# Order of ScalarE's work in the second attention stage of a hybrid decoder layer: the exponential of the next unit ahead of the peer stream's work instead of behind it

## The diff under test

ACT's loop over the units is changed in one place. Before, ACT did in unit n: the copy of the transposed probabilities, its share of the peer stream up to `rows_until[n]` (diagonals, now and then a Gelu, a load of `x`, the end of a chunk), then the exponential of unit n + 1 and what belongs to the mixed output (square, root, copy). After, the share of the peer stream comes last in the unit. The set of instructions is the same, and the order on the other engines too. The first call of `attend` has no stream and stays as it was.

```diff
--- before.py
+++ after.py
@@ -1312,8 +1312,6 @@
             for n, (t, u, nb) in enumerate(ALL_UNITS):
                 act.wait_ge(p_turned, n + 1)
                 act.activation(probs_t[:, u % 2, 0:P * nb], turned[:, 0:P * nb], ACT.Copy).then_inc(p_t_ready, 1)
-                if stream is not None:
-                    stream.scalar(rows_until[n])
                 if n + 1 < len(ALL_UNITS):
                     softmax(n + 1)
                 if u == HEADS + 1:
@@ -1322,6 +1320,8 @@
                     root_mixed(t - 1)
                 if t > 0 and u == TURN_AT:
                     keep_mixed_t(t - 1)
+                if stream is not None:
+                    stream.scalar(rows_until[n])
             root_mixed(COUNT - 1)
             if stream is not None:
                 stream.scalar(until - TAIL // 2)
```

## The computation

```python
def reference(x, mem, ...):
    for l in range(DEPTH):
        proj = rms_norm(h, norm_mix[l]) @ w_in[l]
        ...
        o_mla = mla_attention(c_q, c_kv, k_rope, ...)
        o_dil = dilated_attention(dq.reshape(dshape), dk.reshape(dshape), dv.reshape(dshape))
        mixed = jnp.concatenate([rms_norm(o_mla, grp_norm_mla[l]), rms_norm(o_dil, grp_norm_dil[l])], axis=-1)
        h = h + mixed @ w_out[l]
        h = h + memory_attention(rms_norm(h, norm_mem_q[l]), rms_norm(mem, norm_mem_kv[l]), ...)
        h = h + peer_ffn(rms_norm(h, norm_ffn[l]), ...)
    return rms_norm(h, norm_final)

# in peer_ffn, for a chunk of 128 tokens (C tokens, 8 heads x 16 picks)
        u = u_tab[expert]
        a = jax.nn.gelu(jnp.einsum('cd,chkd->chk', xc, u).astype(jnp.float32), approximate=False)
        coeff = (g * a).astype(xc.dtype)
        return jnp.einsum('chk,chkd->cd', coeff, v_tab[expert])
```

## Baseline

| | us |
|---|---|
| time, median of 3 (lowest to highest) | 3830.76 (3823.41 to 3831.14) |
| the profiled execution: its time, its span | 3823.41, 3821.6 |
| PE, DVE, ACT, POOL busy in the span | 2960.3, 2483.2, 1299.2, 1413.9 |
| PE matmuls of `v` rows in the attention stage (L503, a_acc) | 190.2 |
| ACT's copies of transposed probabilities (L1314), whole kernel | 83.3 |

### Profiler output for the unedited kernel

How to read it: one execution, slowest core, us unless ns; L and a number is a source line. 1 busy time by engine, 2 the same in 40 slices (tenths; PEclk the granted TensorE clock), 3 DMA queues, 4 the chain that set the end, 5 groups by cost and what they waited for, 6 DMA issues and landing times.

```text
span 3821.6 us, 34961 instructions
## 1 busy us (share of the span) xinstructions
PE 2960.3 (77%) x8920; PEld 1529.5 (40%) x8920; DVE 2483.2 (65%) x5699; ACT 1299.2 (34%) x3333; POOL 1413.9 (37%) x1367
## 2 busy tenths in 40 slices
PE   8797967984887499989779787777878787765665
PEld 6645523331444255545444343333333333322222
DVE  0311217786777377667527878877887887788765
ACT  1212311221111144434334534544443444344333
POOL 0000003443576366657523333333333333333332
PEclk9898878997898699999889999999989999999999
DMA  7835145777998999999899999999999999999998
GB/s 289 274 134 198 56 204 188 241 266 257 352 339 323 327 367 341 352 332 347 331 357 350 402 410 415 414 407 421 402 406 420 416 413 396 421 411 413 419 414 351
DMA packets 274454, 1297.10 MB, mean 339 GB/s; under 512 B 27888, under 2 KB 63088, under 8 KB 180464
## 3 DMA queue, kind: packets, MB, share of 16 engines
q0 software_dynamic: 195120, 1073.83, 71.8%
q1 hardware_dynamic: 74384, 203.74, 14.3%
q10 hardware_dynamic: 4752, 17.30, 1.2%
HBM read 1231.07 MB, written 63.70 MB: 339 GB/s over the span
## 4 chain that ended last, share of the span: by engine, by line
DMA 31%; issue 8%; DVE 4%; PE 4%; ACT 3%; POOL 0%; POOLq 0%; DVEq 0%; SPq 0%; ACTq 0%
DMA s_ring<-peer_uv,s_expert 17%; DMA e_more_slots<-peer_uv,s_expert 10%; PE e_acc L503 3%; PE e_product L1860 1%; DVE e_part L427 1%; DMA e_more_slots<-peer_v,s_expert 1%; DMA next_h<-e_h 1%; DMA e_h<-norm_ffn_row 1%; DMA s_scratch<-norm_final_row 1%; DVE s_ring L394 1%; ACT L341 0%; ACT s_diagonal L324 0%; ACT s_gate L343 0%; DVE s_dots L394 0%; DVE e_top_at L1697 0%
## 5 line engine op out<-in xcount | busy, mean ns | idle before, releaser
L503 PE MATMUL e_acc<-s_ring,s_diagonal 128*128 128x512 f32 (+1 forms) x2168 | 913.9, 551 | 384.2 <-ACT s_diagonal L324 357.9
L394 DVE CUSTOM_DVE_ANT_0 s_ring<-s_ring,e_x_copy 128x1024 f32<-128x1024 f32 x548 | 667.0, 1217 | 221.1 <-DMA s_ring<-peer_uv,s_expert 213.3
L503 PEld LDWEIGHTS e_acc<-s_ring,s_diagonal 128*128 128x128 f32 x2168 | 404.1, 202 | 954.2 <-ACT s_diagonal L324 585.1
L278 POOL DMA_INDIRECT s_ring<-peer_uv,s_expert x462 | 438.1, 948 | 790.9 <-DVE e_part L427 544.1
L278 POOL DMA_INDIRECT s_ring<-peer_u,s_expert x331 | 375.0, 1133 | 466.2 <-DVE s_expert L1797 235.5
L278 POOL DMA_INDIRECT s_ring<-peer_v,s_expert x325 | 368.6, 1134 | 346.8 <-PE e_acc L503 98.5
L503 PE MATMUL e_acc<-e_more_slots,s_diagonal 128*128 128x512 f32 (+1 forms) x948 | 378.8, 526 | 148.0 <-ACT s_diagonal L324 137.3
L341 ACT ACTIVATE s_dots<-s_dots 128x1 f32<-128x1 f32 x704 | 142.2, 202 | 960.5 <-DVE s_dots L394 959.7
L324 ACT ACTIVATE s_diagonal<-s_ident,s_gate 128x128 f32<-128x128 f32 x949 | 371.3, 399 | 229.2 <-PE e_acc L503 105.5
L278 POOL DMA_INDIRECT e_more_slots<-peer_uv,s_expert x231 | 217.5, 942 | 404.5 <-DVE e_part L427 264.4
L394 DVE CUSTOM_DVE_ANT_0 s_ring<-s_ring,s_x 128x1024 f32<-128x1024 f32 x245 | 299.4, 1222 | 95.4 <-DMA s_ring<-peer_u,s_expert 63.9
(11 more groups left out here) (233 smaller groups left out, 3644.5 us busy)
## 6 DMA issues: line engine op xcount, KB each, us to landing
w_in_kept<-w_in SPq DMA_DIRECT2D x8, 1104.0 KB, 8.6
w_in_gained<-w_in_kept SPq DMA_DIRECT2D x8, 1104.0 KB, 10.3
p_w_in<-w_in_gained SPq DMA_DIRECT2D x8, 1104.0 KB, 20.2
f_w_big<-w_mem_kv SPq DMA_DIRECT2D x4, 2048.0 KB, 19.2
f_w_big<-peer_w_q_t SPq DMA_DIRECT2D x2, 4096.0 KB, 17.9
peer_scores<-f_stage_s SPq DMA_DIRECT2D x16, 512.0 KB, 5.1
e_mem_scores<-mem_scores SPq DMA_DIRECT2D x2, 4096.0 KB, 14.6
e_mem_values<-mem_values SPq DMA_DIRECT2D x2, 4096.0 KB, 24.9
```

What stands on the lines that cost most here:

```text
L278: pool.indirect_dma_start(out=to, out_offset=None, in_=table, in_offset=bass.IndirectOffsetOnAxis(ap=self.expert[c % PICK_BUFFERS][:, k:k ...
L394: dve.tensor_tensor_reduce(row, row, x[:, :], 1.0, 0.0, ALU.mult, ALU.add, self.dots[:, k:k + 1]).then_inc(self.u_used, 1)
L503: last = pe.matmul(self.acc[:, at:to], self.diagonal[:, made % DIAGONALS, :], row[:, at:to], start=(n == group[0]), stop=(n == group[-1]))
```

## Expected

PE's own order and the arrival of peer rows were taken to set the stage's pace. The sum -3 + (6 + 1.3) / 2, about +1 us, gave 3831 us, range 3821 to 3841.

## Measured

| | before | after |
|---|---|---|
| time, median of 8 (lowest to highest), us | 3818.18 (3805.87 to 3831.14) | 3841.22 (3836.82 to 3848.43) |
| profiled execution, its span, us | 3821.6 | 3852.7 |

A forecast was written before the change was run, and what follows sets the result against it.

The forecast's parts named there:

- What bounds the stage: Second attention stage, about 1300 to 1880 us: PE's own order and the arrival of peer rows set the pace.
- The cost in the root's unit: Once in each of five chunks, 4.1 us stand ahead of the diagonals, some 1.2 us uncovered, 6 us in all.
- the units behind the root: Counted as ordinary units: exponential and a diagonal take 1.7 us, PE's other work covers 2.9 us, so the delay is hidden.
- The chunk's end: At the one chunk end in the stage, ACT's wait of 8.15 us moves later by about 1.3 us.
- Half of the cost absorbed by waits on rows: PE already loses 32.9 us to late peer rows; about half of the added delay should vanish there.
- The gain: Earlier exponential shortens the 9.6 us that PE's transpose weight loads sat idle; at most some 8 us back, likely 3.

## Looking back

### Why the prediction was wrong

The prediction was no difference to speak of: 3831 us, from a gain of 3 us by an earlier exponential and a cost of about 4 us. The kernel became slower, by a ratio of 1.006 (1.0043 to 1.0078), 23 us on 3818. That 3841.22 us lies only just above the range of 3821 to 3841 is luck: the forecast started from 3830.76 us, the median of three executions, and over eight the kernel before takes 3818.18.

**The main cause.** Twelve of the 80 units of the second attention stage, units 1, 2 and 3 (counted from 0) of its chunks two to five, carry the loss: with the new order in these alone the kernel was 22 us slower (ratio 1.0058, 1.0036 to 1.008), and with the new order everywhere but there the time was that of before (1.0004, 0.999 to 1.0017). In them ACT has the mixed output's work besides the exponential, and table loads between exponential, square root and Gelu. The change puts all of it ahead of the diagonals (the coefficient matrices made by ACT) that PE's next matmuls of `v` rows need. In the root's unit of the last chunk PE has 3.4 us of other work from the beginning of ACT's copy on (the weighing ends at 1766.22, the copy began at 1762.80), and the first diagonal is there for it after 4.7 us (1767.51); before, both diagonals were done 1.6 us after the copy began. About half of the loss is that one unit, four times: alone it costs 10 us (1.0027, 1.0013 to 1.0041), and with only the root and its square moved behind the stream 11 of the 23 us were gone (1.0031, 1.0017 to 1.0045). PE pays twice: it waits, and it often runs at the lower clock behind the wait. Of the 29 us by which the stage grew in the traces 14 are idle time and 15 are the same matmuls at a mean granted clock of 0.91 instead of 0.93.

**What bounds the stage: right.** PE's instruction order did. PE's wait for diagonals in the stage rose from 0.2 to 25.7 us, the stage from 599 to 628 us, while the wait on late peer rows stayed at 32 us and the DMA rate fell.

**The cost in the root's unit: right mechanism, too small.** The prediction put 1.2 us in each of five chunks, 6 us. There were four such units in the loop and not five, since the last chunk's root is taken behind the loop in both kernels. PE's waits there were 2.1, 1.7, 1.5 and 1.3 us, 6.7 in all, so this term was nearly right. But the units lost 12.1 us. The missing 5.4 us lie in three of the four units (1.4, 0.2, 1.9 and 1.9 us above the wait), and there PE's matmuls behind the wait came at the lower clock. In the last chunk the granted clock was 1.00 up to the end of a wait of 1.30 us and 0.55 in the 3.5 us behind it, and four matmuls took 3.48 us instead of 1.94; in chunk two the same happened behind a wait of 2.1 us (granted 0.61, four matmuls 2.94 us), and in chunk four two matmuls took 2.07 us instead of 1.08. Not each wait does it: behind the wait of 1.7 us in chunk three four took 1.98 us, and that unit lost 2.0 us only. With the new order in the 12 units alone, waits of 2.48, 1.75 and 1.47 us were followed by matmuls at granted 0.55, 0.54 and 0.67, and one of 1.52 us by matmuls at 1.00. With it in the four root's units alone only the last of the four waits was followed by the lower clock (1.30 us, then 0.57), though one of the others was 2.48 us long. So 7 of 12 such waits were followed by the lower clock, and their length does not tell which. The prediction had no term for a changed clock.

**The step that failed: the units behind the root were taken for ordinary ones.** The prediction held the delay hidden in all but the root's unit and put their cost at nothing. The unit behind it has no root, but ACT begins it, behind the copy, with the table load that the root has made necessary for the exponential, and in the last chunk a Gelu with its own table load follows:

```profile
1773.14 1.28 ACT L1291 ACT_TABLE_LOAD   x1
...
1774.44 1.15 ACT L1291 ACTIVATE a_probs<-a_probs,a_neg_max 128x1024 f32<-128x1024 f32 x1
...
1775.69 1.28 ACT L296 ACT_TABLE_LOAD   x1
1776.99 0.21 ACT L296 ACTIVATE s_dots<-s_dots 128x16 f32<-128x16 f32 x1
1777.11 0.68 ACT L324 ACTIVATE s_diagonal<-s_ident,s_gate 128x128 f32<-128x128 f32 x2
...
1777.55 3.28 PE L503 MATMUL a_acc<-s_ring,s_diagonal 128*128 128x512 f32 x4 [2.03 <-ACT s_diagonal L324]
```

From the table load to the first diagonal that is 3.97 us; PE waited 2.03 us, and the unit lost 3.2 us. The four such units lost 6.2 us.

In unit 3 of chunk four ACT also starts the load of the next `x`, and this start now stands behind a copy that waits for PE:

```profile
1620.93 0.92 ACT L1314 ACTIVATE a_probs_t<-a_turned 128x896 f32<-128x896 f32 x1 [2.55 <-PE a_turned L1491]
...
1624.60 0.60 ACT L1306 ACTIVATE a_mixed_t<-a_turned 128x512 f32<-128x512 f32 x1 [1.73 <-issue]
...
1624.66 0.33 ACTq L307 DMA_DIRECT2D s_x<-next_x  x1
...
1632.34 1.23 DVE L394 CUSTOM_DVE_ANT_0 s_ring<-s_ring,s_x 128x1024 f32<-128x1024 f32 x1 [6.39 <-DMA s_x<-next_x]
...
1636.43 1.04 ACT L1291 ACTIVATE a_probs<-a_probs,a_neg_max 128x896 f32<-128x896 f32 x1 [6.92 <-DVE a_neg_max L1343]
...
1637.47 0.68 ACT L324 ACTIVATE s_diagonal<-s_ident,s_gate 128x128 f32<-128x128 f32 x2
...
1637.91 3.78 PE L503 MATMUL a_acc<-s_ring,s_diagonal 128*128 128x512 f32 x4 [6.34 <-ACT s_diagonal L324]
```

The copy of the probabilities began at 1620.93, and the load was started 3.7 us later; before, it was started 0.06 us behind the beginning of that copy. VectorE waited 6.39 us for `x`, its maximum for the next unit came late, ACT's exponential waited 6.92 us for that, and the diagonals, now behind the exponential, came 6.34 us late for PE. This is a link that the old order did not have: diagonals depend on VectorE's shift through ACT's order. It takes the new order in two units: in unit 3 it makes the load late, and in unit 4 it puts the diagonals behind the exponential. Unit 4 lost 8.1 us in this trace, 4.6 of which came back in the next unit. With the new order in units 1 to 3 alone VectorE still waited 4.21 us for `x`, but the diagonals of unit 4 were there in time, PE waited 2.36 us for the exponential instead, and units 3 to 5 lost 2.4 us net. So the wait of 6.34 us is not part of the 22 us of that kernel.

**The chunk's end: about right.** The prediction let ACT's wait at the one chunk end come 1.3 us later. PE waited 8.85 us there before and 10.67 after, and 10.64 in the kernel that keeps the new order everywhere but in the 12 units and is as fast as before.

**Half of the cost absorbed by waits on rows: wrong.** The prediction let half of the added delay vanish in the 32.9 us that PE loses to late rows. That wait did not shrink: 32.1 us after. When PE is late it frees ring slots late (POOL's wait for PE's matmuls of `v` rows rose from 52.7 to 69.8 us between 1300 us and the end of the stage), so the next rows are requested later; that this is why the wait on rows stayed is a reading of the trace and was not tested apart.

**The gain: as forecast in kind, without effect on the end.** PE's matmuls waited 2.4 us for the exponential before and 0 after. In the kernel with only 12 units in the old order, where this gain is kept and the cost mostly not, the time was the same as before within 0.17%, so what the earlier exponential gives, less the later chunk end, is at most 4 us.

**Table loads.** The Trainium skill, page "ScalarE: Activation LUTs", section "What ACT_TABLE_LOAD costs", gives about 1283 ns for the load and about 1380 ns more for a drain with each switch of set. The trace agrees with the first, 1.28 us. It shows nothing of the second in this place: the root began at 1766.87, 0.01 us behind the end of the load at 1766.86, and the reading ahead of the load ended 0.02 us before it. The measurement decides, and 1.28 us a load is the term to use here.

**What stays open.** Neither part alone makes the whole loss. The exponential alone ahead of the stream cost 12 us (1.0032, 1.0009 to 1.0056); the forecast was at most 8, which the interval includes. The mixed output's work alone ahead cost 12 us as well (1.0032, 1.0015 to 1.0049), but that kernel also changed the first call of `attend`, which took 139.4 us instead of 130.5 in the trace, so what it costs in the second stage alone was not measured. The parts of units 2 and 3, about 11 us together (22 less 10), were not run apart; single traces give 6.2 us for unit 2 in the new kernel (6.0 with the 12 units alone) and 2.4 us net for the late load of `x` in that kernel. The 13 us that the trace after loses at the end of chunk four appear almost whole (11.5 us) also in the trace of the kernel that was as fast as before; but for the 1.8 us of the chunk's end they are not shown to belong to the change. Nor is it shown what sets which of PE's waits is followed by the lower clock.

### What to carry to other kernels

Where an engine off the bound makes small inputs for the one that bounds the kernel, price its whole chain ahead of them unit by unit, table loads included, against what the bounding engine has to run meanwhile; an average unit with slack says nothing of the four or twelve units that have more to do. A wait of the bounding engine can cost more than its length, as TensorE may run slower behind it (1.30 us of wait, then 3.48 us for matmuls of 1.94). Before a wait is moved ahead of work that was free of it, look at what that wait itself hangs on.

### What the runs showed of the hardware that was not expected

A wait of PE of 1.30 us, in a stretch where it had run at the full clock, was followed by matmuls at the lower clock: granted 0.55 for 3.5 us (3.48 us for four matmuls of 512 columns, 1.94 before), and the same in another chunk behind 2.1 us (0.61 for the 4.1 us behind it), but matmuls behind a wait of 1.7 us in a third kept their pace (1.98 us for four). With only the root and its square moved behind the diagonals the wait was gone and these matmuls took 1.94 us. Over three kernels with the new order in the root's unit 7 of 12 waits of 1.3 to 2.5 us had slower matmuls behind them; a wait of 2.48 us had them in one execution (3.55 us for four) and not in another (1.98). The kernel before shows the same behind longer waits on other things: two matmuls behind 8.85 us of wait took 2.05 us (granted 0.50), where two take 1.08 in the root's unit of chunk four.
